# Expert blocks of a mixture-of-experts decoder: fixed first blocks and spread overflow blocks, with the block loop and the final norm pipelined

### Which function is being tuned?

```python
def reference(x, mem, ...):          # one layer
    x = x + hybrid_mixer(rmsnorm(x, norm_mix_g[l]), ...)
    x = x + memory_cross_attention(rmsnorm(x, norm_x_g[l]), rmsnorm(mem, norm_mem_g[l]), ...)
    x = x + hierarchical_moe(rmsnorm(x, norm_moe_g[l]), ...)
    return rmsnorm(x, norm_f_g)

def hierarchical_moe(xn, w_rg, b_rg, w_re, b_re, w1, w3, w2):
    ...                              # top-1 of 4 groups, then top-2 of its 8 experts
    gate = p_g * jax.nn.softmax(top_v, axis=-1)
    expert = g_idx[:, None].astype(jnp.int32) * EXPERTS_PER_GROUP + top_i.astype(jnp.int32)
    ...                              # rows sorted by expert, padded to blocks of 128 rows of one expert
    def block_ffn(args):
        tok, e = args
        xb = xt[tok]
        hb = jax.nn.silu(xb @ w1[e]) * (xb @ w3[e])
        return hb @ w2[e]
    ...
    y = jnp.einsum('nk,nkd->nd', gate.astype(xt.dtype), y_assign)
```

### What was edited?

The first 128 rows of each of the 32 experts get a fixed block of their own, whose weights are loaded by plain DMAs with an address known ahead; up to 31 further blocks take the rows beyond 128 and are gathered as before. The fixed and the gathered blocks are computed in one mixed order. The weights of a matrix come in rows of 4096 elements instead of 2048, into a ring of four buffers, the fourth of which and the row buffers lie over the normed rows. The first three blocks' weights are issued before the scatter. On PE the next block's first products come ahead of the second product of the block in hand, with the rows transposed two blocks ahead. The clearing of the row buffer moves to the mixer, as seven stores. The final loop has four gather buffers, three norm buffers, Ln and Exp in place of Sqrt and a reciprocal, and VectorE adds the next chunk's rows before it norms the last one. The host lays the weights out to match.

The diff is cut to its core; where a loop is rewritten only its new lines are shown, and the old ones are in the listing above.

```diff
-NBLK = 64
+NOV = 31
+NBLK = NE + NOV
...
-    w1_d = din("w1r", [NE * 2 * 128, 2048])
-    w3_d = din("w3r", [NE * 2 * 128, 2048])
-    w2_d = din("w2r", [NE * 2 * 128, 2048])
+    we_d = [din("w1r", [NE * 128, 4096]), din("w3r", [NE * 128, 4096]), din("w2r", [NE * 128, 4096])]
...
+            wring = sbn(pbc, "wring", 3, [128, 3, 4096], BF16)
...
-                w1b = sbn(pc, "w1b", 2, [128, 8, 512], BF16)
-                w3b = sbn(pc, "w3b", 2, [128, 8, 512], BF16)
-                w2b = sbn(pc, "w2b", 2, [128, 4, D], BF16)
-                xb = sbn(pc, "xb", 2, [128, D], BF16)
                 xbT = sbn(pc, "xbT", 2, [128, 8, 128], BF16)
                 hgT = sbn(pc, "hgT", 2, [128, 4, 128], BF16)
                 slt = sbn(pc, "silu", 2, [128, 512])
-                ob = sbn(pc, "ob", 2, [128, D])
-                rg = [sbn(pc, "rga", 2, [128, D]), sbn(pc, "rgb", 2, [128, D])]
-                yo = sbn(pc, "yo", 2, [128, D])
-                stc = sbn(pc, "stc", 2, [128, 4])
+                ob = sbn(pc, "ob", 3, [128, D])
+                stc = sbn(pc, "stc", 3, [128, 4])
+            def wtile(n, m):
+                return wring[n % 4][:, m, :] if n % 4 < 3 else xn3B[:, 4 * m:4 * m + 4, :].rearrange("p a b -> p (a b)")
+            def xrow(n):
+                return xn3B[:, 12 + n % 4, :]
+            def rgt(k, c):
+                return wring[k][:, c % 4 // 2, :].bitcast(F32)[:, c % 2 * D:(c % 2 + 1) * D]
+            def yot(c):
+                return wring[2][:, c % 3, :].bitcast(F32)[:, 0:D]
+            seq = ([((e + 0.5) / NE, e) for e in range(NE)]
+                   + [(0.14 + 0.85 * ((j % 16) + (0.5, 0.9)[j // 16]) / 16, NE + j) for j in range(NOV)])
+            seq = [blk for place, blk in sorted(seq)]
...
+            def rows_T(n):
+                pe.wait_ge(xb_in[n % 4], 16 * (n // 4 + 1))
+                if n >= 2:
+                    pe.wait_ge(xbT_rdy, n - 1)
                 for k in range(8):
+                    ins = pe.transpose(out=xbT_bank[n % 2][:, k * 128:(k + 1) * 128], in_=xrow(n)[:, k * 128:(k + 1) * 128],
                                        identity=identb[:])
                 ins.then_inc(xbT_ps, 1)
+            def up(n):
+                pe.wait_ge(xbT_rdy, n + 1)
+                pe.wait_ge(gath_in[n % 4], 48 * (n // 4 + 1))
+                if n >= 2:
+                    pe.wait_ge(hg_rdy, n - 1)
+                for m in range(2):
+                    w = wtile(n, m).rearrange("p (k f) -> p k f", k=8)
                     for fc in range(4):
                         for kc in range(8):
+                            ins = pe.matmul(banks[2 * (n % 2) + m][:, fc * 128:(fc + 1) * 128],
+                                            lhsT=w[:, kc, fc * 128:(fc + 1) * 128], rhs=xbT[n % 2][:, kc, :],
+                                            start=kc == 0, stop=kc == 7)
                     ins.then_inc(up_ps, 1)
+            def down(n):
+                w = wtile(n, 2).rearrange("p (k f) -> p k f", k=4)
+                pe.wait_ge(hg_rdy, n + 1)
                 for half in range(2):
+                    if n:
+                        pe.wait_ge((ob_a, ob_v)[half], n)
                     for fc in range(4):
+                        ins = pe.matmul(banks[4 + half][:], lhsT=hgT[n % 2][:, fc, :], rhs=w[:, fc, half * 512:(half + 1) * 512],
+                                        start=fc == 0, stop=fc == 3)
                     ins.then_inc(dn_ps, 1)
+            rows_T(0)
+            rows_T(1)
+            up(0)
+            for n in range(NBLK):
+                if n + 2 < NBLK:
+                    rows_T(n + 2)
+                if n + 1 < NBLK:
+                    up(n + 1)
+                down(n)
...
+            def copy_rows(n):
+                act.wait_ge(xbT_ps, n + 1)
+                if n >= 2:
+                    act.wait_ge(up_ps, 2 * (n - 1))
+                act.copy(out=flat(xbT[n % 2]), in_=xbT_bank[n % 2]).then_inc(xbT_rdy, 1)
+            def silu_up(n):
+                act.wait_ge(up_ps, 2 * n + 1)
+                if n >= 2:
+                    act.wait_ge(hg_rdy, n - 1)
                 table(AF.Silu)
+                act.activation(out=slt[n % 2][:], in_=banks[2 * (n % 2)][:], func=AF.Silu).then_inc(silu_rdy, 1)
+            def copy_down(n):
+                act.wait_ge(dn_ps, 2 * n + 1)
+                if n >= 3:
+                    act.wait_ge(ob_st[n % 3], 16 * (n // 3))
+                act.copy(out=ob[n % 3][:, 0:512], in_=banks[4][:]).then_inc(ob_a, 1)
+            copy_rows(0)
+            copy_rows(1)
+            silu_up(0)
+            for n in range(NBLK):
+                if n + 2 < NBLK:
+                    copy_rows(n + 2)
+                if n + 1 < NBLK:
+                    silu_up(n + 1)
+                copy_down(n)
             for c in range(NCH):
+                s = stc[c % 3]
                 act.wait_ge(fin_acc, 2 * c + 2)
+                table(AF.Ln)
+                if c >= 3:
+                    act.wait_ge(fnrm_v, c - 2)
                 act.activation(out=bjunk[:], in_=acc[:, c, :], func=AF.Square, accum_out=s[:, 0:1]).then_inc(fnrm_a, 1)
+                act.wait_ge(fnrm_a, 3 * c + 1)
+                act.activation(out=s[:, 1:2], in_=s[:, 0:1], func=AF.Ln, scale=1.0 / D, bias=epsc[:, 0:1]).then_inc(fnrm_a, 1)
+                act.wait_ge(fnrm_a, 3 * c + 2)
+                act.activation(out=s[:, 2:3], in_=s[:, 1:2], func=AF.Exp, scale=-0.5).then_inc(fnrm_a, 1)
...
+            dstep_(dve.tensor_scalar(out=blocks[:], in0=blocks[:], scalar1=-1.0, scalar2=0.0, op0=ALU.add, op1=ALU.max))
...
+            dstep_(dve.tensor_scalar(out=start0[:], in0=biota[:, 0:NE], scalar1=128.0, scalar2=None, op0=ALU.mult))
...
+            dstep_(dve.tensor_tensor(out=delta[:], in0=pstart[:], in1=start0[:], op=ALU.subtract))
...
+            dstep_(dve.tensor_scalar(out=flat(isov), in0=flat(posA), scalar1=128.0, scalar2=None, op0=ALU.is_ge))
...
+            dstep_(dve.tensor_tensor(out=flat(dfull), in0=flat(dfull), in1=flat(isov), op=ALU.add))
...
+            def hidden(n):
+                dve.wait_ge(up_ps, 2 * n + 2)
+                dve.wait_ge(silu_rdy, n + 1)
+                if n >= 2:
+                    dve.wait_ge(dn_ps, 2 * (n - 1))
+                dve.tensor_tensor(out=flat(hgT[n % 2]), in0=banks[2 * (n % 2) + 1][:], in1=slt[n % 2][:],
+                                  op=ALU.mult).then_inc(hg_rdy, 1)
+            def copy_down(n):
+                dve.wait_ge(dn_ps, 2 * n + 2)
+                if n >= 3:
+                    dve.wait_ge(ob_st[n % 3], 16 * (n // 3))
+                dve.tensor_copy(out=ob[n % 3][:, 512:1024], in_=banks[5][:]).then_inc(ob_v, 1)
+            hidden(0)
+            for n in range(NBLK):
+                if n + 1 < NBLK:
+                    hidden(n + 1)
+                copy_down(n)
+            def add_rows(c):
+                dve.wait_ge(gath_in[c % 4], 48 * len(range(c % 4, NBLK, 4)) + 32 * (c // 4 + 1))
                 for k in range(2):
                     if k:
                         dve.wait_ge(fin_acc, 2 * c + 1)
+                    dve.scalar_tensor_tensor(out=acc[:, c, :], in0=rgt(k, c), scalar=gate2[:, c, k:k + 1],
                                              in1=acc[:, c, :], op0=ALU.mult, op1=ALU.add).then_inc(fin_acc, 1)
+            def final_norm(c):
+                dve.wait_ge(fnrm_a, 3 * (c + 1))
+                if c >= 3:
+                    dve.wait_ge(y_st[c % 3], 16 * (c // 3))
+                dve.scalar_tensor_tensor(out=yot(c), in0=acc[:, c, :], scalar=stc[c % 3][:, 2:3], in1=gf[:], op0=ALU.mult,
                                          op1=ALU.mult).then_inc(fnrm_v, 1)
+            for c in range(NCH + 1):
+                if c < NCH:
+                    add_rows(c)
+                if c:
+                    final_norm(c - 1)
...
+            def load_weights(n):
+                if n >= 4:
+                    pool.wait_ge(dn_ps, 2 * (n - 3))
+                for m in range(3):
+                    pool.dma_start(out=wtile(n, m), in_=we_d[m][seq[n] * 128:(seq[n] + 1) * 128, :]).then_inc(gath_in[n % 4], 16)
+            for n in range(3):
+                load_weights(n)
             pool.wait_ge(dest_rdy, 1)
+            pool.wait_ge(xz_st, 16 * 7)
             for c in range(NCH):
                 for k in range(2):
                     pool.indirect_dma_start(
...
                         in_=xn3B[:, c, :], in_offset=None).then_inc(scat, 16)
             barrier(pool, 2)
 
+            last_row = pool.to_reg(NE * 128 - 1)
+            load_weights(3)
+            for n in range(4, NBLK):
+                if seq[n] < NE:
+                    load_weights(n)
+                else:
+                    j = seq[n] - NE
+                    pool.wait_ge(dn_ps, 2 * (n - 3))
+                    for m in range(3):
                         pool.indirect_dma_start(
+                            out=wtile(n, m), out_offset=None, in_=we_d[m][:, :],
```

(119 more changed lines are left out.)

58 lines of the change are left out of this document (8 added, 50 removed).

### Where does the old version spend its time?

One profiled execution on the slowest core, in us unless ns is written; L12 is line 12 of the kernel. 1 busy time (PEld: TensorE's weight loads), 2 busy tenths in 40 slices (PEclk: granted clock), 3 DMA queues, 4 the chain that ended last, 5 costly groups with the idle time before them and its releaser, 6 DMA issues.

```text
span 3703.2 us, 46068 instructions; the slowest of 8 cores (3584.0 to 3703.2 us)
## 1 busy us (share of the span) xinstructions
PE 1979.0 (53%) x13944; PEld 1214.9 (33%) x13944; DVE 1213.5 (33%) x2669; ACT 1156.6 (31%) x2060; POOL 905.1 (24%) x1071
## 2 busy tenths in 40 slices
PE   2478888877677768614555542134333433435540
PEld 1244444433333333312343331133323333334430
DVE  1355666757265564501333334000000000000116
ACT  1356666654344434302433331001100110111112
POOL 3233333221412222100000001422232232233433
PEclk9788988999898989856777775566776777777875
DMA  8865663432524333294000000899999999994226
GB/s 193 155 125 128 133 130 100 154 117 80 143 91 97 120 92 114 64 216 126 18 12 18 18 1 20 180 187 183 184 186 183 182 186 184 182 194 116 61 80 238
DMA packets 170352, 462.26 MB, mean 125 GB/s; under 512 B 32000, under 2 KB 54784, under 8 KB 160384
## 3 DMA queue, kind: packets, MB, share of 16 engines
q0 software_dynamic: 95152, 216.10, 35.2%
q1 hardware_dynamic: 65744, 209.64, 18.0%
q10 hardware_dynamic: 9216, 33.56, 2.9%
HBM read 666.83 MB, written 102.76 MB: 208 GB/s over the span
## 4 chain that ended last, share of the span: by engine, by line
PE 29%; DMA 25%; DVE 15%; issue 12%; POOL 6%; ACT 6%; another core or an unknown queue 5%; DVEq 1%; ACTq 0%; SPq 0%; POOLq 0%
DMA s_w2b<-w2r,s_idxWi 17%; PE bank L479 7%; PE bank L459 5%; DVE s_cacc L1382 4%; PE bank L808 4%; DMA s_Wkv<-w_xkv 3%; PE bank L743 3%; PE bank L816 2%; DMA s_xTs<-xT_seq 2%; DMA x1s<-s_x1o 2%; PE bank L693 2%; POOL s_w3b L1918 1%; POOL s_w1b L1918 1%; POOL s_xTb L1815 1%
## 5 line engine op out<-in xcount | busy, mean ns | idle before, releaser
L808 PE MATMUL bank<-s_xbT,s_w1b 128*128 128x128 bf16 x2048 | 207.8, 293 | 594.8 <-DMA s_w2b<-w2r,s_idxWi 570.3
L808 PEld LDWEIGHTS bank<-s_xbT,s_w1b 128*128 128x128 bf16 x2048 | 194.6, 137 | 604.8 <-issue 604.8
L1760 DVE TENSOR_TENSOR s_hgT<-bank,s_silu 128x512 bf16<-128x512 f32 x64 | 44.3, 692 | 1036.3 <-PE bank L808 909.4
L479 PE MATMUL bank<-s_wsb,s_xTb 128*128 128x512 bf16 x1536 | 362.2, 389 | 25.3 <-DMA s_wsb<-wst 15.2
L1382 DVE SCALAR_TENSOR_TENSOR s_cacc<-s_pre,s_convw,s_cacc 128x512 f32<-128x512 f32 x480 | 360.2, 750 | 36.6 <-ACT s_cacc L892 2.2
L1918 POOL DMA_INDIRECT s_w1b<-w1r,s_idxWi x128 | 127.5, 996 | 756.8 <-PE bank L816 732.9
L1219 ACT ACTIVATE s_silu<-bank 128x512 f32<-128x512 f32 x64 | 38.2, 597 | 741.2 <-PE bank L808 695.6
L1815 POOL TENSOR_SCALAR s_xTb<-s_xTs,s_gmix 128x512 bf16<-128x512 f32 x128 | 200.0, 1564 | 136.4 <-DMA s_xTs<-xT_seq 135.7
L459 PE MATMUL bank<-s_xTb,s_Wk 128*128 128x512 bf16 x768 | 211.8, 426 | 0.0
L479 PEld LDWEIGHTS bank<-s_wsb,s_xTb 128*128 128x128 bf16 x1536 | 147.2, 100 | 196.6 <-issue 45.2
L479 PE MATMUL bank<-s_Wv,s_xTb 128*128 128x512 bf16 x768 | 190.9, 393 | 33.1 <-ACT s_vw L914 33.1
(11 more groups left out here) (259 smaller groups left out, 3476.1 us busy)
## 6 DMA issues: line engine op xcount, KB each, us to landing
s_wsb<-wst SPq DMA_DIRECT2D x74, 1024.0 KB, 5.0
s_xt<-xseq ACTq DMA_DIRECT2D x64, 512.0 KB, 4.5
s_xTs<-xT_seq SPq DMA_DIRECT2D x128, 256.0 KB, 3.6
obuf<-s_ob SPq DMA_DIRECT2D x64, 512.0 KB
wst<-w_in POOLq DMA_DIRECT2D x16, 1024.0 KB, 12.3
xbuf<-s_zrow SPq DMA_DIRECT2D x64, 256.0 KB, 13.4
s_xb<-xbuf SPq DMA_DIRECT2D x64, 256.0 KB
x1s<-s_x1o POOLq DMA_DIRECT2D x32, 256.0 KB, 4.7
```

Of the source, the lines that this page charges most:

```text
L479: ins = pe.matmul(bk[:], lhsT=xin(s)[:, kc, c * 128:(c + 1) * 128], rhs=w[:, kc, off:off + 512], start=kc == 0, stop=kc == 7)
L808: ins = pe.matmul(bk[:, fc * 128:(fc + 1) * 128], lhsT=w[:, kc, fc * 128:(fc + 1) * 128], rhs=xbT[p][:, kc, :], start=kc == 0, stop=kc == 7)
```

### What were the times without the change?

| | |
|---|---|
| median of 3 runs | 3714.98 us (3703.69 to 3772.15) |
| the profiled execution's own time | 3704.24 us |
| its span, slowest core (core 2) | 3703.2 us |
| spans of the eight cores | 3584.0 to 3703.2 us |
| busy PE / DVE / ACT / POOL | 1979.0 / 1213.5 / 1156.6 / 905.1 us |
| DMA share of the expert stage from 2340 to 3300 us | 0.99 to 1.04 |
| q0 software_dynamic, whole span | 216.10 MB, 35.2% of 16 engines |
| q1 hardware_dynamic, whole span | 209.64 MB, 18.0% of 16 engines |

### What was expected?

DMA engines were taken to bound the expert stage while weights arrive. Savings 228 - 35 + 45 + 30 - 10 + 20 = 278, less 20 for ring gaps, took 3715 to about 3455 us, range 3380 to 3545.

### What happened to the run time?

The edit saved 6.4% of the run time.

The changed kernel takes 3488.95 us, the median of 4 runs (3462.20 to 3502.04), against 3717.01 us before: a ratio of 0.936 (95% interval 0.9265 to 0.9455), 228 us less by the medians. Two of the four runs fell in a slower state of the chip, in which one die has a lower clock; the ratio goes by the others, whose mean is 3475 us. The profiled execution took 3462.20 us, its slowest core (core 6) 3460.9 us.

What follows compares the result with a forecast made beforehand.

Steps and rivals of the forecast that it cites:

- The main cause: Expert stage: empty blocks placed between full ones cost only their rows, 35 us of DMA instead of 228 us.
- the ring of four: Expert stage: with the empty blocks between full ones, the four weight buffers keep the DMA queue full.
- The price of an empty block: End of the expert stage: sixteen empty blocks run alone from 3366 to 3594 us, about 14 us each, 228 us.
- The allowance for gaps: Expert stage: 20 us taken off the summed saving of 278 for gaps in the ring.
- The size of the prefetch: Routing and scatter: three blocks' weights load there, saving up to 60 us, counted as 45.
- The loss was expected in the scatter: Scatter queues behind the early weights, so the prefetch's saving of up to 60 us was counted as 45.
- their rows: Expert stage: row transfers of the spread empty blocks still cost 15 x 2.3 = 35 us of DMA.
- The attention stage: Zero stores leave it, so 1 MB projection pieces drop from 17.7 us to about 6.5 us each; worth 30 us.
- the mixer: Mixer stage: the zero stores moved there cost it perhaps 10 us.
- the final loop: Final gather and norm: pipelined, it approaches its DMA bytes, 75 us, from 109 us; counted as saving 20.
- The rival: Expert stage: plain casting loads slow, 53 us a block instead of 19.5, near 4430 us; given little, slower overall 0.02.

### Why was the prediction right, and where its sum was off?

**The main cause is the one that was forecast.** The old kernel ended its expert stage with 15 to 19 empty blocks at 9 to 14 us each, with the DMA engines 20% busy on core 2 and 29% on core 5; the changed kernel puts them under the weight loads of full blocks. With 15 of them left out of the old kernel and nothing else changed on the path, the time fell from 3685.9 to 3491.5 us, 194 us, where the whole change took 228 us off 3717.0. On core 2 the expert stage went from 1240 us to 1011 without them (on another chip, whose DMA engines moved 1.9% more), and to 1024 by the change.

**Spreading needs buffers.** The prediction gave the gain to the place of the empty blocks and the ring of four together. Spread alone, in the old kernel with its two buffers, they gave 25 us of 3686: while an empty block holds one buffer, no weights are asked for, and the DMA engines were 88% busy in place of full. In the changed kernel with the old order on the engines the place is worth 81 us: 3515.4 us with the empty blocks last, 3434.6 us with them between full ones, on one chip. The pipelined order makes up for part of a bad place: with the empty blocks last the expert stage took 1054 us in the old order, at 8.8 us for an empty block, and 1025 us in the pipelined one, at 5.75 us. With the empty blocks between full ones it is not shown to give anything. That it is the ring, and not the plain loads or the three gathers for a block in place of six, which came with it, is read from the chain of waits and was not tested by itself.

**The rest of the change made empty blocks cheaper too.** The forecast had only their place. With them last and the old order on the engines, the changed kernel still took 3515.4 us where the old one beside it took 3679.1, 164 us less. Part of that is the other stages and the earlier weights, and part is that an empty block cost 8.8 to 9.4 us there on both dies, where the old kernel, on another chip, paid 12 to 15 us on one of them. On this chip too the old kernel had a longer die, cores 4 to 7 by some 70 us; in this kernel they are not (medians of the dies 3477 and 3441 us).

**The price of an empty block was read from the slower die.** The forecast's 228 us for 16 blocks is right for the core it was read from (some 10 us of it are the last full block, so the sixteen took 13.6 us each), but not for the chip. The chain of waits of the old kernel among the empty blocks shows three second products on core 2, and then two on core 5:

```profile
3441.14 3.57 PE bank L816 x8
...
3456.32 2.55 PE bank L816 x8
...
3459.73 8.70 another core or an unknown queue
...
3469.61 1.90 PE bank L816 x8
```

```profile
3400.86 1.89 PE bank L816 x8
...
3409.63 1.89 PE bank L816 x8
```

The period is 12 to 15 us on core 2, 15.2 and 13.3 in these lines, and 8.8 us on core 5. So the second die had only an estimated 130 to 170 us to gain from its 15 to 19 empty blocks, and its cores now set the end: core 6, with 49 full blocks, was 73 us shorter than the slowest core before and is the slowest now.

**The allowance for gaps met no gaps.** The forecast took 20 us off for gaps in the ring. There were none to see: the two queues' shares add to 1.00 over the stage. With the ring and the spread blocks kept and the old order back on the engines, the stage was 17 us shorter at the median, and core 2 moved 153.4 MB in 800 us where the changed kernel moved 150.3. But a kernel with the pipelined order moved 153.4 MB too, on another chip than the changed kernel's, so this is a difference of chips and no cost of the order.

**The size of the prefetch is not settled.** It was put at 45 us net. With the first three blocks' weights issued behind the scatter, the ratio to the old kernel rose by what makes 12 us, within the noise; the expert stage was 38 us longer and the two steps ahead of it 11 us shorter, 27 us net, and about 40 if some 15 us are allowed for the chip (an estimate from what the DMA engines moved). The loss was expected in the scatter, behind the weights in the queue; most of it, 9 us, lies in the load of the routing constants, which takes 11.67 us beside the weights and 2.04 us without.

**The sum came out close partly because terms cancelled.** On core 2 placing, scatter and expert blocks together gave 204 us, where the terms forecast for them (empty blocks gone, their rows, prefetch, gaps) make 228 - 35 + 45 - 20 = 218. The attention stage gave 32 us (30 forecast), with the clearing of the row buffer moved to the mixer; the mixer lost 20 us (10), 6 at the median of the cores, in a stage that differs by 30 us from core to core; the final loop gave 34 us, 27 at the median (20), its chunk going from 6.0 to 3.8 us. That makes 250 us for the 258 of the forecast, the final loop paying for what the blocks and the mixer fell short. The slowest core after is core 6, 8 us longer than core 2. The rest of the 34 us between the forecast, 3455, and the median, 3489, is mostly the spread of the runs: the profiled one took 3462 us.

**The rival was wrong.** The way to lose was that plain casting loads are slow, 53 us for a block by the projection weights. The rate was 0.160 MB per us of engine time, as for the gathered ones, and the projection pieces fell from 17.8 to 8.2 us once the zero stores beside them were gone; before, the queue that carries these stores held 61% of the engines from 1586 to 1702 us.

**Left open.** Why an empty block costs 12 to 15 us on one die and 8.8 on the other. A part is the TensorE clock. Among the empty blocks of the old kernel the engines of core 2 and then of core 5 were busy like this (PE first, in us and matmuls; the granted clock is the third number from the end):

```profile
3366.00:3592.00 226.00, 134.18 (x1350) 98.21 (x1351) 22.83 (x33) 35.71 (x50) 90.72 (x91) 0.83 0.20 56
```

```profile
3305.00:3473.00 168.00, 116.34 (x1510) 93.38 (x1511) 25.58 (x37) 40.12 (x55) 101.67 (x102) 0.98 0.29 85
```

The clock of 0.83 lies between the levels of 1.2 and 2.4 GHz: the eight matmuls of a second product take 3.57 us in one block and 1.90 us in another. For the 80 matmuls of a block PE was busy 8.0 us on core 2 and 6.2 on core 5, so by this estimate the clock is about 1.8 of the some 5 us between the two. The 8.70 us in the fence of core 2 above is no plain wait: PE works on the next block's first products in it. In that block and the one before it, gaps of about 2 us, before VectorE in one and between matmuls in the other, have no releaser that the profile can name. On a second chip the longer die was the other one: a run of the old kernel gave 3571 to 3596 us on cores 0 to 3 and 3651 to 3670 on cores 4 to 7, while without the empty blocks the dies' medians, 3451 and 3443 us, differ by 8 us. So the gap between the dies goes with the empty blocks, but what lowers the clock there and makes the gaps is not shown, nor what in the changed kernel ended them.

### What carries over to other kernels?

Blocks that move no data are not free: they cost a full turn of the engines, and where a queue sets the pace they should lie under a transfer. That takes enough buffers that the next real transfer is asked for before the empty block is worked off; in the old kernel with two buffers the order of the blocks alone gave 25 us, in the changed one with four it was worth 81. Where the DMA engines are full, a reordering on PE gave nothing that these runs show. And before a difference of 2% between kernels that ran on different chips is put down to the kernels, compare a stretch in which both do the same.

### What did the runs show of the hardware?

A transfer issued beside full queues waits for its share. The routing constants took 11.67 us beside the weights and 2.04 us alone, and a 256 KB load of rows landed in a median of 20.1 us in the changed kernel's expert stage (core 2, 2450 to 3250 us); where the empty blocks were put last, with no weights beside them, the chain of core 2 has two such loads at 4.66 and 4.82 us. The Trainium skill's page "DMA: Bandwidth & Descriptors", section "Queues, rings and completion order", says that each DMA engine goes round-robin between the queue rows that have work for it, a packet at a time; by that rule a load in a queue of its own is slowed and not held up to the end. The trace agrees: the rows landed in 20.1 us, where the last of a block's three 1 MB loads of weights took 37.3.

The cast from float32 cost the DMA engines the same for gathered rows of 2048 elements and plain rows of 4096: 0.161 and 0.160 MB written per us of engine time, on one chip. It is not the same on every chip: with the same loop and full queues a core moved 147.6 MB in 800 us on one and 150.4 MB on another.
